# Expert routing ahead of the row transposes, two experts' tables ahead of the first gather, biases split beside the first expert

**Profile.** How to read it: one execution, slowest core, us unless ns; L and a number is a source line. 1 busy time by engine, 2 the same in 40 slices (tenths; PEclk the granted TensorE clock), 3 DMA queues, 4 the chain that set the end, 5 groups by cost and what they waited for, 6 DMA issues and landing times.

```text
span 3193.7 us, 34392 instructions
## 1 busy us (share of the span) xinstructions
PE 2846.3 (89%) x13127; PEld 2178.2 (68%) x13127; DVE 2057.2 (64%) x2787; ACT 1452.8 (45%) x1837; POOL 791.6 (25%) x266
## 2 busy tenths in 40 slices
PE   3986899489999999999999986979799989888998
PEld 1444664468778877887777774866677767666776
DVE  4235641579989999999899985276444434755443
ACT  1124230067777676676677762234233223433431
POOL 0202500034454444445444530100000200000002
PEclk7996559589999999999999997989799999889999
DMA  6123111168898888888989893311111222111111
GB/s 242 54 71 110 70 53 54 38 266 354 344 365 354 349 355 315 344 347 350 362 355 360 345 351 126 120 53 45 62 54 54 106 85 87 55 54 53 54 53 53
DMA packets 105629, 584.34 MB, mean 183 GB/s; under 512 B 7824, under 2 KB 19088, under 8 KB 78448
## 3 DMA queue, kind: packets, MB, share of 16 engines
q1 hardware_dynamic: 91952, 531.91, 42.9%
q0 software_dynamic: 11888, 41.30, 3.5%
q10 hardware_dynamic: 1616, 8.82, 0.7%
HBM read 565.23 MB, written 25.69 MB: 185 GB/s over the span
## 4 chain that ended last, share of the span: by engine, by line
PE 51%; DVE 28%; DMA 8%; issue 7%; ACT 5%; POOL 0%; ACTq 0%; DVEq 0%; SPq 0%; POOLq 0%
PE ps L150 48%; DVE t_wl L154 13%; DMA t_w<-in_exp_w_down 6%; DVE t_ms L158 2%; ACT t_wh L170 2%; PE ps L2102 2%; DVE t_xt L154 2%; DVE t_a L162 1%; DVE t_ac L154 1%; ACT L170 1%; DVE t_cst L154 1%; DVE t_ms L162 1%; ACT t_a L170 1%; DMA t_xT<-in_xT 1%; DVE t_a L154 1%
## 5 line engine op out<-in xcount | busy, mean ns | idle before, releaser
L150 PE MATMUL ps<-t_wh,t_xt 128*128 128x512 f32 x3168 | 1026.3, 401 | 30.0 <-DVE t_wl L154 20.6
L170 ACT ACTIVATE t_wh<-t_w 128x2048 fp32r<-128x2048 f32 x396 | 749.0, 1920 | 321.3 <-PE ps L150 134.1
L154 DVE TENSOR_TENSOR t_wl<-t_w,t_wh 128x2048 fp32r<-128x2048 f32 x330 | 784.9, 2433 | 111.4 <-ACT t_wh L170 111.0
L150 PEld LDWEIGHTS ps<-t_wh,t_xt 128*128 128x128 f32 x3168 | 599.1, 189 | 189.9 <-DVE t_wl L154 37.3
L150 PE MATMUL ps<-t_wl,t_xt 128*128 128x512 f32 x1584 | 626.8, 396 | 0.0
L154 POOL TENSOR_TENSOR t_wl<-t_w,t_wh 128x2048 fp32r<-128x2048 f32 x66 | 350.4, 5309 | 377.5 <-ACT t_wh L170 377.5
L150 PE MATMUL ps<-t_hh,t_ph 128*128 128x512 f32 x800 | 332.8, 416 | 24.5 <-DVE t_hl L154 22.5
L150 PEld LDWEIGHTS ps<-t_wl,t_xt 128*128 128x128 f32 x1584 | 300.1, 189 | 70.5
L154 POOL TENSOR_TENSOR t_pl<-t_w,t_ph 128x1024 fp32r<-128x1024 f32 (+1 forms) x32 | 75.1, 2348 | 1052.6 <-ACT t_ph L170 1052.6
L150 PE MATMUL ps<-t_hl,t_ph 128*128 128x512 f32 x800 | 324.7, 406 | 0.0
L150 PE MATMUL ps<-t_hh,t_pl 128*128 128x512 f32 x800 | 322.7, 403 | 0.0
(11 more groups left out here) (367 smaller groups left out, 3871.5 us busy)
## 6 DMA issues: line engine op xcount, KB each, us to landing
t_w<-in_exp_w_up SPq DMA_DIRECT2D x132, 2048.0 KB, 8.5
t_w<-in_exp_w_down SPq DMA_DIRECT2D x66, 2048.0 KB, 9.1
t_w<-in_w_in SPq DMA_DIRECT2D x27, 2048.0 KB, 7.6
t_w<-in_ada_w SPq DMA_DIRECT2D x12, 2048.0 KB, 8.0
t_w<-in_w_out SPq DMA_DIRECT2D x6, 2048.0 KB, 8.4
t_yl<-yrd POOLq DMA_DIRECT2D x8, 1024.0 KB, 13.1
t_w<-in_cmp_w SPq DMA_DIRECT2D x4, 2048.0 KB, 7.8
xd<-t_xT ACTq DMA_DIRECT2D x2, 2048.0 KB, 7.0
```

The lines of the kernel that those rows point to most:

```text
L150: return e.matmul(out, lhsT, rhs, start=start, stop=stop, skip_group_check=True)
L154: return e.tensor_tensor(out, a, b, op)
L170: return e.activation(out, a, f, bias=bias, scale=scale, accum_out=acc)
```

**Old kernel.**

| what | before |
|---|---|
| median of three runs | 3191.77 us (3188.01 to 3196.9) |
| the profiled execution, its own time | 3195.58 us |
| its span in the trace | 3193.7 us |
| TensorE busy, share of the span | 89% |
| VectorE busy | 64% |
| chain that ended last: TensorE, VectorE, DMA, issue, ScalarE | 51%, 28%, 8%, 7%, 5% |
| low part of a weight piece on VectorE, mean | 2.433 us |
| high part of a weight piece on ScalarE, mean | 1.920 us |
| granted TensorE clock, 590 to 640 us | 0.50 |
| granted TensorE clock, 660 to 670 us | 1.00 |

**Task.**

```python
logits = (xt @ router_w + router_b).astype(jnp.float32)      # 512 x 32
top_vals, top_idx = lax.top_k(logits, TOP_K)                 # TOP_K = 4
gates = jax.nn.softmax(top_vals, axis=-1)
...
def expert_block(args):
    e, xb = args                                             # 128 rows of one expert
    hu = xb @ w_up[e] + b_up[e]                              # 1024 -> 2048
    g = jnp.minimum(hu[:, :D_FF], SWIGLU_LIMIT)
    lin = jnp.clip(hu[:, D_FF:], -SWIGLU_LIMIT, SWIGLU_LIMIT)
    glu = g * jax.nn.sigmoid(SWIGLU_ALPHA * g)
    return ((lin + 1.0) * glu) @ w_down[e] + b_down[e]       # 1024 -> 1024
...
y = jax.ops.segment_sum(y_rows * row_gate[:, None].astype(y_rows.dtype), row_tok, num_segments=t + 1)[:t]
```

**Modification.** The additions to the shift run on ScalarE instead of VectorE. The logits come ahead of the row transposes, with the eight slices of `h1` as the outer loop; the transposes follow in two halves, around the counting products, and all their copies go to ScalarE. The counting products take bf16 operands (0, 1 and small whole numbers) and are merged into eight. The comparisons of the expert choice and the sums of the gate matrix become wide operations. Two tables instead of eight are made ahead of the first gather; the others are made in the loop, two at a time, in experts 0 to 11 and 16 to 18. The biases of `exp_b_up` come early into a tile of their own, are rounded by ScalarE, and their remainders are taken by VectorE between two pieces of expert 0; expert 0 adds its bias after its products. VectorE takes the low parts of the first three weight pieces ahead of the low part of expert 0's rows, and ScalarE the high parts ahead of the transposed gates. Long runs of removed lines are cut below; they stand in the functions above.

```diff
-    mask = sb("mask", [128, NB, 32], stack=arena)
+    mask = sb("mask", [128, NB, 32], BF16, stack=arena)
+    trib = sb("trib", [128, 128], BF16, stack=arena)
+    onesb = sb("onesb", [128, 128], BF16, stack=arena)
+    tok4 = sb("tok4", [128, NB], stack=arena)
...
+    bst = sb("bst", [128, 2 * D], stack=arena_h)
+    arena_h.close()
     hs, xs = [sb(f"xt{i}", [128, 2 * D], stack=arena) for i in range(2)]
-    bsp = sb("bsp", [96, 2 * D], BF16, stack=arena)
-    selb = sb("selb", [96, 33], BF16, stack=arena)
+    bsp = sb("bsp", [128, 2 * D], BF16, stack=arena)
+    selb = sb("selb", [128, 33], BF16, stack=arena)
...
-        n = 8 * (e // 8) + 8 + 2 * (e % 8)
-        return [n, n + 1] if e % 8 < 4 and n < NE else []
+        if e < 12:
+            return [2 * e + 2, 2 * e + 3]
+        return [2 * e - 6, 2 * e - 5] if 16 <= e < 19 else []
...
-        e.wait_ge(*on("m.xl", 2 * n + 1))
-        if n == 0:
-            e.wait_ge(*on("m.bias"))
         bs = []
         for q in range(4):
             b, was = pu.take(("up", 4 * n + q), [("m.g" if q % 2 == 0 else "m.l", 2 * n + q // 2)])
             room(e, was)
-            mm(e, b[:, :], selb[:, n:n + 1].to_broadcast([96, 128]), bsp[:, up_cols(q)], True, False)
+            if n:
+                mm(e, b[:, :], selb[:, n:n + 1].to_broadcast([128, 128]), bsp[:, up_cols(q)], True, False)
             bs.append(b)
+        e.wait_ge(*on("m.xl", 2 * n + 1))
         for k in range(8):
             p = up_at(n) + k
             if k == 4 and new_tables(n):
...
             for q in range(4):
                 c = up_cols(q)
                 ins = three(e, bs[q][:, :], xs[:, 1024 * (k // 4):1024 * (k // 4) + 1024], k % 4, whi[p % 4][:, c],
-                            wlo[p % 4][:, c], False, k == 7)
+                            wlo[p % 4][:, c], n == 0 and k == 0, n > 0 and k == 7)
+            if n == 0 and k == 7:
+                e.wait_ge(*on("m.bias"))
+                for q in range(4):
+                    ins = mm(e, bs[q][:, :], selb[:, 0:1].to_broadcast([128, 128]), bsp[:, up_cols(q)], False, True)
...
-        for n in range(2 * NB):
...
         b, was = pm.take(("m.lg",), [("m.lgb",)])
         room(e, was)
         rw = C("rw").rearrange("p (k n) -> p k n", k=8)
-        for blk in range(NB):
-            for k in range(8):
-                ins = mm(e, b[:, 32 * blk:32 * blk + 32], h1[:, k, blk_(blk)], rw[:, k, :], k == 0, k == 7)
+        for k in range(8):
+            e.wait_ge(*on("m.h", k))
+            for blk in range(NB):
+                ins = mm(e, b[:, 32 * blk:32 * blk + 32], h1[:, k, blk_(blk)], rw[:, k, :], k == 0 and blk == 0, k == 7)
         ins.then_inc(up("m.lg"), 1)
+        pe_rows_out(e, 0)
+        pe_rows_out(e, 1)
         b, was = pm.take(("m.pos",), [("m.cnt",)])
         room(e, was)
+        e.wait_ge(*on("m.trib"))
         e.wait_ge(*on("m.mask"))
-        for blk in range(NB):
-            for k in range(blk + 1):
-                mm(e, b[:, 32 * blk:32 * blk + 32], C("tri") if k == blk else ones[:, :], mask[:, k, :], k == 0, k == blk)
         for k in range(NB):
-            ins = mm(e, b[:, 128:160], ones[:, :], mask[:, k, :], k == 0, k == 3)
+            mm(e, b[:, 32 * k:32 * k + 32], trib[:, :], mask[:, k, :], k == 0, False)
+            ins = mm(e, b[:, 32 * k + 32:160], onesb[:, :], mask[:, k:k + 1, :].to_broadcast([128, NB - k, 32]), False, k == 3)
         ins.then_inc(up("m.pos"), 1)
+        pe_rows_out(e, 2)
+        pe_rows_out(e, 3)
+        pe_tables(e, range(2))
         b, was = pm.take(("m.gm",), [("m.gmT",)])
         room(e, was)
         e.wait_ge(*on("m.gm"))
         for blk in range(NB):
             ins = e.transpose(b[0:32, blk_(blk)], gm[:, blk, :], ident)
         ins.then_inc(up("m.gmt"), 1)
-        pe_tables(e, range(8))
         pe_turn_x(e, 0)
...
+    def pe_rows_out(e, blk):
+
+        for hf in range(2):
+            b, was = pu.take(("m.row", 2 * blk + hf), [("m.row8", 2 * blk + hf)])
+            room(e, was)
+            for k in range(4):
+                ins = e.transpose(b[:, blk_(k)], h1[:, 4 * hf + k, blk_(blk)], ident)
+            ins.then_inc(up("m.row", 2 * blk + hf), 1)
...
-            e.wait_ge(*on("m.lg"))
+            e.wait_ge(*on("m.row", 7))
...
-        for blk in range(NB):
-            e.wait_ge(*on("m.row", 2 * blk + 1))
-            act(e, by8(hrow[blk], 1), of8(pm.at(("m.row", 2 * blk + 1))), ACT.Copy).then_inc(up("m.rowA", blk), 1)
+        for k in range(8):
+            e.wait_ge(*on("m.hm", k))
+            act(e, h1[:, k, :], h1[:, k, :], ACT.Identity, bias=modT[:, 24 + k:25 + k]).then_inc(up("m.h", k), 1)
+        e.wait_ge(*on("bup"))
+        act(e, bsp[:, :], bst[:, :], ACT.Copy).then_inc(up("m.bcast"), 1)
+        for n in range(2 * NB):
+            e.wait_ge(*on("m.row", n))
+            act(e, by8(hrow[n // 2], n % 2), of8(pu.at(("m.row", n))), ACT.Copy).then_inc(up("m.row8", n), 1)
         e.wait_ge(*on("m.gd"))
         act(e, gt[:, :, :], gt[:, :, :], ACT.Exp).then_inc(up("m.gexp"), 1)
+        for p in range(3):
+            act_piece(e, p)
         e.wait_ge(*on("m.gmt"))
         act(e, gmT[:, :], pm.at(("m.gm",))[0:32, :], ACT.Copy).then_inc(up("m.gmT"), 1)
         act_turn_x(e, 0)
-        for p in range(3):
-            act_piece(e, p)
...
     def dve_router(e):
-        for blk in range(NB):
-            e.wait_ge(*on("m.row", 2 * blk))
-            e.tensor_copy(by8(hrow[blk], 0), of8(pm.at(("m.row", 2 * blk)))).then_inc(up("m.rowV", blk), 1)
         e.wait_ge(*on("m.lg"))
         tt(e, lg[:, :, :], pm.at(("m.lg",))[:, 0:128].rearrange("p (n e) -> p n e", n=NB), bcm(C("rb"), NB, 32),
            ALU.add).then_inc(up("m.lgb"), 1)
         e.wait_ge(*on("m.lgb"))
         for blk in range(NB):
             e.max(top[:, blk, :], lg[:, blk, :]).then_inc(v.up(), 1)
+        for blk in range(NB):
             e.wait_ge(*v.last())
             e.max_index(tix[:, blk, :], top[:, blk, :], lg[:, blk, :]).then_inc(v.up(), 1)
         e.wait_ge(*v.last())
         e.tensor_copy(tif[:, :, :], tix[:, :, 0:4]).then_inc(v.up(), 1)
         e.wait_ge(*v.last())
-        for blk in range(NB):
...
+        tt(e, oh[:, :, :, :].rearrange("p n j e -> p (n j) e"), bcm(io32, 4 * NB, 32),
+           bc(tif[:, :, :].rearrange("p n j -> p (n j)"), 4 * NB, 32), ALU.is_equal).then_inc(v.up(), 1)
+        e.wait_ge(*v.last())
+        red(e, posm[:, :, :], oh[:, :, :, :].rearrange("p n j e -> p n e j"), ALU.add).then_inc(v.up(), 1)
+        e.wait_ge(*v.last())
+        e.tensor_copy(mask[:, :, :], posm[:, :, :]).then_inc(up("m.mask"), 1)
         tt(e, gt[:, :, :], top[:, :, 0:4], top[:, :, 0:1].to_broadcast([128, NB, 4]), ALU.subtract).then_inc(up("m.gd"), 1)
-        e.wait_ge(*on("m.gexp"))
...
+        ts(e, posm[:, :, :], posm[:, :, :], -1.0, ALU.add, 1e6, ALU.mult).then_inc(v.up(), 1)
+        qv = vq[:, 0:128].rearrange("p (n e) -> p n e", n=NB)
+        stt(e, qv, oh[:, :, 2, :], 2.0, oh[:, :, 1, :], ALU.mult, ALU.add).then_inc(v.up(), 1)
+        e.wait_ge(*v.last())
+        stt(e, qv, oh[:, :, 3, :], 3.0, qv, ALU.mult, ALU.add).then_inc(v.up(), 1)
+        e.wait_ge(*v.last())
+        tt(e, vals[:, :, :, 1], qv, bc(tok4[:, :], NB, 32), ALU.add).then_inc(v.up(), 1)
         b = pm.at(("m.pos",))
         e.wait_ge(*on("m.pos"))
         tt(e, posm[:, :, :], posm[:, :, :], b[:, 0:128].rearrange("p (n e) -> p n e", n=NB), ALU.add).then_inc(v.up(), 1)
+        e.wait_ge(*v.last())
+        dve_hot(e, 0)
+        dve_hot(e, 1)
         e.tensor_copy(cnt[:, :], b[:, 128:160]).then_inc(up("m.cnt"), 1)
-        qv = vq[:, 0:128].rearrange("p (n e) -> p n e", n=NB)
...
+        g1 = st[:, 0:4]
+        e.wait_ge(*on("m.gexp"))
+        red(e, g1, gt[:, :, :], ALU.add).then_inc(v.up(), 1)
+        e.wait_ge(*v.last())
+        e.reciprocal(g1, g1).then_inc(v.up(), 1)
+        e.wait_ge(*v.last())
+        tt(e, gt[:, :, :], gt[:, :, :], bc(g1, NB, 4), ALU.mult).then_inc(v.up(), 1)
+        dve_index(e, range(2))
+        gv = vq[:, :].rearrange("p (x e) -> p x e", e=32)
+        e.wait_ge(*v.last())
+        tt(e, gv, oh[:, :, :, :].rearrange("p n j e -> p (n j) e"), bc(gt[:, :, :].rearrange("p n j -> p (n j)"), 4 * NB, 32),
+           ALU.mult).then_inc(v.up(), 1)
+        e.wait_ge(*v.last())
+        red(e, gm[:, :, :], vq[:, :].rearrange("p (n j e) -> p n e j", n=NB, j=4), ALU.add).then_inc(up("m.gm"), 1)
+
+    def dve_bias(e):
+
+        e.wait_ge(*on("m.bcast"))
+        for j in (64, 96):
+            tt(e, bst[j:128, :], bst[j:128, :], bsp[j:128, :], ALU.subtract).then_inc(v.up(), 1)
             e.wait_ge(*v.last())
-            ts(e, vals[:, blk, :, 1], qv[:, blk, :], vq[:, 256 + blk:257 + blk], ALU.add).then_inc(v.up(), 1)
...
+            e.tensor_copy(bsp[j:128, :], bst[j:128, :]).then_inc(v.up() if j == 64 else up("m.bias"), 1)
+            e.wait_ge(*(v.last() if j == 64 else on("m.bias")))
 
...
```

(87 more changed lines are left out.)

**Outcome.** The kernel now needs 1.2% less time.

| what | before | after |
|---|---|---|
| median of three runs | 3191.77 us | 3151.98 us (3146.94 to 3158.03) |
| the profiled execution, its own time | 3195.58 us | 3158.03 us |
| span | 3193.7 us | 3156.2 us |
| TensorE, VectorE busy | 89%, 64% | 90%, 65% |
| first product of expert 0 | 647.67 us | 600.55 us |

The ratio of after to before is 0.9876, 95% interval 0.9858 to 0.9895: 39.6 us less, between 33.5 and 45.3. The two spans differ by 37.5 us.

What follows compares the result with a forecast made beforehand. One chain of TensorE, VectorE and one gather decides when the expert loop starts; TensorE bounds the loop, keeping the earlier start. 50 - 1.5 - 2.6 = 46, say 45 with queueing: 3147 us, range 3137 to 3161.

Steps and rivals of the forecast that it cites:

- Logits ahead of the row transposes: Chain before the expert loop: logits, each group following its slice of normalised rows, end at 574.5 instead of 588.43, 14 us.
- Counting products and two tables: Chain before the gather: eight bf16 products of some 1.5 us instead of 6.17; two tables 3.4 instead of 13.46.
- What releases the gather: Start of expert 0's gather: expected near 588, behind two tables ending near 587.5, the bias split having left the chain.
- The gather, 4.7 us: Before expert 0: the gather lands in 4.7 us like the old one, while VectorE splits three pieces, 2.3 us each.
- First product: Start of expert 0's products: 598 instead of 647.7 us, a gain of 50 us.
- Bias split: Leaves the chain; about 7.6 us of VectorE among expert 0's pieces, delaying that expert's end by some 1.5 us.
- Three more experts with tables in the loop: Expert loop: fifteen experts carry tables instead of twelve, two tables costing 0.86 us, so 2.6 us given back.
- The way to slower, a lower clock of TensorE in the loop: Loop clock granted about 4% lower after the denser start, costing 51 us, about 3198; slower given 0.02.
- queueing: Row copies, stores and gather: a little queueing takes the summed gain from 46 to 45 us.

**Why the prediction was right in its time and wrong in three of its terms.**

The main cause of the measured outcome: the stage between the mixer and the first expert product was one chain of waits with TensorE, VectorE and one gather taking turns, and the change took 47.1 us out of that one chain (first product at 600.55 us instead of 647.67). 37.9 of them reached the layers behind the experts, and the median fell by 39.8 us to 3151.98. Forecast were 45 us and 3147, range 3137 to 3161. The largest shares by the two traces are six tables fewer ahead of the gather (11.8 us of the chain), the bias split leaving it (11.6), and the logits' earlier end (10.2). Three parts were tested on their own. With eight tables put back into the changed kernel, the first product came 6.6 us later and the layers 4.1 (time ratio to before 0.99 instead of 0.9876, intervals overlapping). The difference of the stage, 11.8 us, holds 2.9 that are not the six tables: the same eight took 10.57 us there and 13.46 in the kernel before, at granted clocks of 0.64 and 0.50. Of the 8.9 that are left, 2.3 are taken back, since with two tables the store of the rows takes over as what releases the gather. With the bias remainders left out of the kernel before, the first product came 12.7 us earlier, 0.8 of them by logits that happened to end earlier in that trace. With all row transposes put back ahead of the logits, the logits ended 4.2 us later and the first product came 2.3 us later. The additions on ScalarE, the wide operations and the order of the first weight pieces were not run alone; what they bring is told only by the differences of the stages.

Point by point:

- **Logits ahead of the row transposes, 14 us: 10.2, and only 4.2 of them by the order.** They ended at 578.25, not 574.5. The step that failed is their duration. From the first product at 564.37 the forecast leaves 10.1 us for them, close to the 9.89 that they took behind the transposes; put first, they took 13.88. The granted clock was 0.50 of full speed, 1.2 GHz, from their start to their end:

```profile
565.00:578.00 13.00, 13.00 (x63) 13.00 (x63) 3.20 (x5) 5.75 (x7) 0.00 (x0) 0.50 0.00 0
```

  (Window of the changed kernel: its length, busy PE, PEld, DVE, ACT and POOL, then the granted clock, DMA share and GB/s. Just before, TensorE had been idle from 560.1 to 564.4.) The Trainium skill, TensorE: Matmul & The Clock Gate, Part 1, says that the array's clock is gated by how busy TensorE has been lately, with a table of just these two speeds. The two levels, 0.50 and 1.00, are those of the traces; the share of busy time alone does not tell which is granted here, as TensorE was busy for all of the 13 us above and stayed at 0.50. With all transposes ahead of the logits again, the clock rose to 1.00 (576 to 578 us) and was back at 0.50 within the same logits (580 to 582 us), with TensorE busy in both windows. There they took 8.43 us at a mean clock of 0.82 (574 to 582 us), in the kernel before 9.89 at 0.72 (579 to 588 us): length times clock is 6.9, 7.1 and, for the 13.88 us, 6.9, so the clock accounts for the difference. The change of order turned out to be worth 2.3 us at the first product and 0.3 us, nothing that can be told from noise, at the layers.
- **Counting products and two tables: right as a mechanism, too large as sizes.** The eight bf16 products took 0.53 us (1.5 assumed), the two tables 1.7 (3.4 assumed). It was luck that these errors made up for most of the 3.75 us by which the logits were late: the tables ended at 588.3 (587.5 said).
- **What releases the gather: the wrong path.** The gather was to start near 588, behind the tables. It started at 590.66, 2.4 us behind them, when the store of the last rows had landed (590.38).
- **The gather, 4.7 us: 6.2.** It took 6.20 us from its start; the one before took 4.38. GpSimd's own part was 2.75 us instead of 1.04, with VectorE subtracting weight pieces beside it. With eight tables, where VectorE was on a reduction of one input when it began, it was 1.04 again. That alone does not explain the longer landing: with all transposes first GpSimd's part was 1.04 too, and the landing still took 5.58. The rest stays open.
- **First product: 598 said, 600.55 measured**, a gain of 47.1 instead of 50. The gather's later start and longer landing cost 4.2 us; from the landing to the first product it took 3.7 us where the forecast leaves 5.3, which gave 1.6 back.
- **Bias split (rounding the biases and taking their remainders on VectorE) inside expert 0, 1.5 us: 6.4.** This is the term that failed most. Expert 0, from its first product to the transposes of its hidden rows, took 41.2 us instead of 34.0, 7.2 longer. Leaving the remainders out of the changed kernel brought it to 34.8, so the split costs 6.4. Doing expert 0's weight piece 7 on VectorE instead of GpSimd, with the split as it is, brought it to 36.2: 5.0 of the 6.4 are a collision with GpSimd, and the 1.4 that are left are of the size that was forecast as displacement. The timeline of the changed kernel shows it:

```profile
615.31 4.71 POOL L154 TENSOR_TENSOR t_wl<-t_w,t_wh 128x2048 fp32r<-128x2048 f32 x1 [9.25 <-ACT t_wh L170]
615.58 6.59 DVE L154 TENSOR_TENSOR t_bst<-t_bst,t_bsp 32x2048 f32<-32x2048 f32 x1
```

  GpSimd's subtraction starts 0.27 us earlier and ends at 620.02; VectorE's ends at 622.17, 2.15 us after it, close to the 2.29 us that it takes alone. By these times it stood, rather than ran slowly. The Trainium skill, SBUF — State Buffer, in the section on SBUF's two separate sides, describes a port pair that a VectorE operation with two SBUF inputs and a GpSimd operation that reads SBUF share, held by whichever starts first for its whole instruction. The trace agrees: 6.59 us here, 2.30 with GpSimd's subtraction taken away. Then TensorE waited 5.1 us for the low part of piece 6, and the next twelve of its matmuls took 5.30 us at a granted clock of 0.53. Windows of the changed kernel:

```profile
621.00:625.00 4.00, 0.00 (x0) 0.00 (x0) 3.93 (x3) 1.62 (x1) 0.00 (x0) 0.86 0.00 0
626.00:631.00 5.00, 5.00 (x13) 3.89 (x14) 4.29 (x2) 0.00 (x0) 2.75 (x1) 0.53 0.84 318
```

  and with piece 7 on VectorE, where the wait was 0.8 us and the clock stayed at 2.4 GHz:

```profile
621.00:625.00 4.00, 3.17 (x14) 2.26 (x13) 4.00 (x5) 1.92 (x1) 0.00 (x0) 1.00 0.02 4
626.00:631.00 5.00, 4.13 (x22) 2.90 (x21) 5.00 (x3) 2.89 (x2) 1.89 (x1) 1.00 0.90 371
```

  The kernel before had the same thing in its trace, and the forecast made nothing of it: two hot masks (the comparisons behind a table) of 0.69 us each took 5.72 us together beside a subtraction of GpSimd's that had started 1.16 us earlier:

```profile
650.78 5.74 POOL L154 TENSOR_TENSOR t_wl<-t_w,t_wh 128x2048 fp32r<-128x2048 f32 x1 [12.04 <-ACT t_wh L170]
651.94 5.72 DVE L154 TENSOR_TENSOR t_ms<-t_cst,t_posm 128x512 f32<-128x512 f32 x2
```

- **Three more experts with tables in the loop, 0.86 us each, 2.6 us: the price is borne out early, the sum at the end is not shown.** From expert 0's transposes of hidden rows to expert 9's, the five kernels that make tables in every expert there took 345.0 to 346.5 us, and the three that skip four of them (the kernel before, with and without the bias remainders, and the changed one with eight tables ahead of the gather) 341.5 to 343.4: on the mean 3.4 us for four experts. But from the same start to the layers the kernels with fifteen such experts took 1304.0 to 1309.5 us and those with twelve 1306.8 to 1307.5, so three more are not told from chance there. In the two traces compared, the gain falls from 39.9 us in expert 0 to 35.0 at expert 9 and is 37.9 behind the loop.
- **The way to slower, a lower clock of TensorE in the loop, did not happen**: the granted clock from 900 to 1300 us was 0.99 in both kernels. (The forecast read 0.9 and above for the whole loop; the page of the kernel before has 0.8 in the slice in which the loop starts.)

In sum: 47.1 - 7.2 - 2.0 = 37.9 us in the traces (the 2.0 being whatever the loop took back), against a forecast of 50 - 1.5 - 2.6 = 46, from which 1 was taken for queueing. The stage, most of its parts and the claim that an earlier start is kept were right. The median came within 5 us of the forecast, and the traces fell 8 us short of its sum: 2.9 at the first product and 5.7 in expert 0, of which the collision is 5.0. That the miss was no larger is in part the luck of errors with opposite signs.

**What to carry to other kernels.**

Where one chain of several engines stands ahead of a long saturated loop, count what can leave it, and then ask what each piece meets in its new place: here the bias split was worth 11.9 us on the chain and cost 6.4 in the loop, 5.0 of them because a subtraction on VectorE started 0.27 us behind one on GpSimd. A duration of TensorE work holds for the clock at which it was read: the logits took 9.89 us behind the transposes and 13.88 ahead of them, so compare granted clocks before moving such a block. Putting one block of TensorE ahead of another brought 2.3 us at the first product where 14 had been counted. And ask what else the next step waits for: with the tables early, the store of the rows held the gather.

**What the runs showed of the hardware.**

- A subtraction of two SBUF inputs on VectorE that started while GpSimd did one ended only after it: 6.59 us instead of 2.29, in three of the traces (the changed kernel, with eight tables put back, with the transposes first); 2.30 in both where GpSimd did no subtraction beside it (the split ahead of the weight pieces, piece 7 on VectorE).
- A short cast from PSUM, 0.14 us, was not held up by a subtraction of GpSimd's: it ran at 664.20 us in the kernel before, GpSimd being busy from 662.77 for 6.00 us.
- GpSimd's own part of the first indirect gather took 1.04 us when VectorE was idle or on a reduction of one input at its start, and 2.21 to 3.34 us beside its subtractions.
- The same 32 logit products (64 matmuls in the trace) took 8.43, 8.99 and 9.89 us behind the transposes and 13.87 to 13.88 ahead of them. Length times granted clock was 6.9 to 7.3 us.
- TensorE stayed at a granted clock of 0.50 through 13 us of logits without a gap (565 to 578 us in the changed kernel), and fell from 1.00 to 0.50 within logits, while busy, where the transposes came first.
- The landing of the gather, 4.38 to 4.51 us in the kernels of before and 5.58 to 6.24 in four of the changed ones, was not explained.
